# Summed parts turned in the last three of four state passes, six low tiles given to raw weights, and x1 added by identity products

### What is the reference?

```python
x = x + 0.5 * swiglu(rms_norm(x, ffn1_norm), ffn1_w_gate, ffn1_w_up, ffn1_w_down)
x = x + hybrid_mixer(rms_norm(x, mix_norm), w_in, ...)          # "x1" enters here
x = x + 0.5 * swiglu(rms_norm(x, ffn2_norm), ffn2_w_gate, ffn2_w_up, ffn2_w_down)
return rms_norm(x, final_norm)

# hybrid_mixer
z = h @ w_in                            # q, k, v | mLSTM q, k, v, o, i, f | gates g_a, g_m
y_a = sliding_window_attention(q_a, k_a, v_a, sinks) @ w_att
h_m = mlstm_chunkwise(q_m, k_m, v_m, i_m + b_i, f_m + b_f)      # chunks of 128
#   state before a chunk: a decayed sum over earlier tokens of v_t (outer) k_t,
#   and v = h @ w_v, so it is (sum over tokens of h_t (outer) k_t), then times w_v
y_m = (sigmoid(o_m) * rms_norm(h_m)) @ w_mlstm
y = sigmoid(g_a) * y_a + sigmoid(g_m) * y_m
return y @ w_out
```

### What was edited?

In passes 1 to 3 of the state sums, VectorE first adds the high and low tile of each of the six window tiles into the place of the high one (`x_sum`), in steps 2 to 11. Each step then has two transposes of the sum; ScalarE rounds the result to `ht_hi`, and VectorE subtracts it from the same result for `ht_lo`, so it now waits for ScalarE. The low tiles 0, 1, 4, 5, 6 and 7 become raw weight buffers from the second gate on; STATE_RAW is 4 from U_GM + 4 on and LAST_RAW 1, where they were 2 from U_GM and 4. Later buffers (`hm_hi`, `x2`, `gain` and others) move to other tiles; `hgain` is loaded by ScalarE's queue at k = 2 of the values.

`x1t` enters the sum in PSUM by two products with the identity before the output projection, and the last down projection adds on to the same PSUM, with the factor 1/2 put into the hidden rows. The last residual addition falls away; the squares and the last gain read PSUM. The last turn of the hidden rows stands two units later, and the output is split 384 to 640 columns, with one store on each of two queues.

```diff
-RAW, MID_RAW, KEYS_RAW, LATE_RAW, STATE_RAW, LAST_RAW = 4, 2, 1, 4, 2, 4
+RAW, MID_RAW, KEYS_RAW, TURNED_RAW, SUMMED_RAW, LATE_RAW, STATE_RAW, LAST_RAW = 4, 2, 1, 2, 4, 4, 4, 1
 KEYS_SLOT = RAW + MID_RAW
-LATE_SLOT = KEYS_SLOT + KEYS_RAW
+TURNED_SLOT = KEYS_SLOT + KEYS_RAW
+SUMMED_SLOT = TURNED_SLOT + TURNED_RAW
...
+TURN_LAST = 4
+LAST_ACT = 384
...
+SUMMED_PASS = 1
+SUM_STEPS = {2: 2, 4: 3, PRE: 4, PRE + 1: 5, PRE + 3: 6, PRE + 4: 7}
...
+        x_sum = region(ra_base, h_base)("x_sum", [P, KT, S])
...
+        for i, tile in enumerate((0, 1, 4, 5, 6, 7)):
+            w_raw.append(over_window(lo_tile + tile)(f"w_raw_window{i}", [P, D]))
...
-        for i, tile in enumerate((lo_tile + 2, lo_tile + 3, hi_tile + 4, hi_tile + 5, lo_tile + 4, lo_tile + 5)):
+        for i, tile in enumerate((lo_tile + 2, lo_tile + 3, hi_tile + 2, hi_tile + 3, hi_tile + 5)):
...
-                                   (LATE_RAW, U_ATT + 4, N_UNITS), (STATE_RAW, U_GM, N_UNITS),
+                                   (TURNED_RAW, U_GA, N_UNITS), (SUMMED_RAW, U_GA + 3, N_UNITS),
+                                   (LATE_RAW, U_ATT + 4, N_UNITS), (STATE_RAW, U_GM + 4, N_UNITS),
                                    (LAST_RAW, U_OUT, N_UNITS))
...
-            elif KEYS_SLOT <= raw(n) < LATE_SLOT:
+            elif TURNED_SLOT <= raw(n) < SUMMED_SLOT:
+
+                sp.wait_ge(b["h_cols"], PRE)
+                sp.wait_ge(b["own_lo"], 1)
+            elif SUMMED_SLOT <= raw(n) < LATE_SLOT:
+
+                sp.wait_ge(b["window_summed"], 2 + raw(n) - SUMMED_SLOT + 1)
...
+                                          start=(opens and k == 0 and i == 0), stop=(k == last and i == 2),
+                                          skip_group_check=not opens)
...
+        def summed(s):
+            return s // PRE >= SUMMED_PASS
+
+        def turned_sum(s):
+            return turned_hi if s % 2 == 0 else turned_lo
...
+            if summed(s):
+                pe.wait_ge(b["window_summed"], 2 * (p - SUMMED_PASS) + 2)
+            window = [(x_sum, turned_sum(s))] if summed(s) else [(ra_hi.bitcast(F32), turned_hi),
+                                                                 (ra_lo.bitcast(F32), turned_lo)]
+            for a, o in window:
                 for t in range(2):
-                    mm = nc.tensor.transpose(o[:, t * P:(t + 1) * P],
-                                             a[:, 2 * p + t, c * P:(c + 1) * P].bitcast(F32), ident[:])
+                    mm = nc.tensor.transpose(o[:, t * P:(t + 1) * P], a[:, 2 * p + t, c * P:(c + 1) * P], ident[:])
...
-            nc.scalar.copy(ht_hi[s % 2][:], turned_hi).then_inc(b["ht_hi"], 1)
+            nc.scalar.copy(ht_hi[s % 2][:], turned_sum(s) if summed(s) else turned_hi).then_inc(b["ht_hi"], 1)
...
+                    act.wait_ge(b["ml_scores"], 1)
+                    act.wait_ge(b["n_state"], 1)
+                    act.dma_start(hgain[:], head_gain).then_inc(s_hgain, 16)
...
-            nc.vector.tensor_copy(ht_lo[s % 2][:], turned_lo).then_inc(b["ht_lo"], 1)
+            if summed(s):
+                dve.wait_ge(b["ht_hi"], s + 1)
+                nc.vector.tensor_tensor(ht_lo[s % 2][:], turned_sum(s), ht_hi[s % 2][:].bitcast(F32),
+                                        ALU.subtract).then_inc(b["ht_lo"], 1)
+            else:
+                nc.vector.tensor_copy(ht_lo[s % 2][:], turned_lo).then_inc(b["ht_lo"], 1)
+
+        def dve_sum_window(dve, k):
+            if k == min(SUM_STEPS.values()):
+                dve.wait_ge(*done(U_O - 1))
+                dve.wait_ge(b["own_hi"], 1)
+                dve.wait_ge(b["own_lo"], 1)
+            nc.vector.tensor_tensor(x_sum[:, k, :], ra_hi[:, k, :].bitcast(F32), ra_lo[:, k, :].bitcast(F32),
+                                    ALU.add).then_inc(b["window_summed"], 1)
...
+                if s in SUM_STEPS:
+                    dve_sum_window(dve, SUM_STEPS[s])
...
-                    pair_products(pe, n, o[:, half * HALF:(half + 1) * HALF], hi, lo, 2 * u, KT - 1)
+                    pair_products(pe, n, o[:, half * HALF:(half + 1) * HALF], hi, lo, 2 * u, KT - 1, unit is ml_unit)
+
+            def open_residual(half):
+                c = slice(half * HALF, (half + 1) * HALF)
+                nc.tensor.matmul(ps[0][:, c], ident[:], x1t[:, c], start=True, stop=False, skip_group_check=True)
...
+            open_residual(0)
+            open_residual(1)
             pe.wait_ge(b["y_lo"], 1)
             pairs(out_unit, ps[0], y_hi, y_lo, 0, (0, 2))
...
-                    if half == 0 and u == 2:
+                    if half == 0 and u == TURN_LAST:
...
-                    pair_products(pe, n, ps[0][:, half * HALF:(half + 1) * HALF], f_hi, f_lo, 2 * u, FT - 1)
+                    pair_products(pe, n, ps[0][:, half * HALF:(half + 1) * HALF], f_hi, f_lo, 2 * u, FT - 1, False)
...
-                act.wait_ge(b["x3"], half + 1)
-                nc.scalar.activation(sil[half][:], x2[:, c], ACT.Square,
+                act.wait_ge(*done(U_D2 + FT // 2 * (half + 1) - 1))
+                nc.scalar.activation(sil[half][:], ps[0][:, c], ACT.Square,
                                      accum_out=one["ss2" if half else "ss3"][:]).then_inc(b["x3_squares"], 1)
-            act.wait_ge(b["x3_sum"], 1)
-            nc.scalar.activation(one["root2"][:], one["ss2"][:], ACT.Sqrt, bias=col[:, C_EPS:C_EPS + 1],
+            act.wait_ge(b["x3_mean"], 1)
+            act.wait_ge(b["x3_squares"], 2)
+            nc.scalar.activation(one["root2"][:], one["ss2"][:], ACT.Sqrt, bias=one["ss3"][:],
                                  scale=1.0 / D).then_inc(b["token_root"], 1)
 
             act.wait_ge(b["x3_gained"], 1)
             act.wait_ge(b["token_rstd"], 2)
-            nc.scalar.activation(o_t[:, 0:HALF], o_t[:, 0:HALF], ACT.Copy,
+            nc.scalar.activation(o_t[:, 0:LAST_ACT], o_t[:, 0:LAST_ACT], ACT.Copy,
                                  scale=one["rstd2"][:]).then_inc(b["out_a"], 1)
+            act.wait_ge(b["out_a"], 1)
+            act.dma_start(out[:, 0:LAST_ACT], o_t[:, 0:LAST_ACT]).then_inc(b["stored"], 16)
...
-                nc.vector.tensor_tensor(x2[:, c], ps[0][:, c], x1t[:, c], ALU.add).then_inc(b["x2"], 1)
+                nc.vector.tensor_copy(x2[:, c], ps[0][:, c]).then_inc(b["x2"], 1)
...
+            nc.vector.tensor_scalar(one["turn"][:], one["rstd2"][:], 0.5, None,
+                                    ALU.mult).then_inc(step, 1)
+            dve.wait_ge(step, steps.up())
...
-                                               one["rstd2"][:], sil[blk % 2][:, 0:width], ALU.mult,
+                                               one["turn"][:], sil[blk % 2][:, 0:width], ALU.mult,
...
-            def last_residual(half):
-                c = slice(half * HALF, (half + 1) * HALF)
-                dve.wait_ge(*done(U_D2 + FT // 2 * (half + 1) - 1))
-                nc.vector.scalar_tensor_tensor(x2[:, c], ps[0][:, c], 0.5, x2[:, c], ALU.mult,
-                                               ALU.add).then_inc(b["x3"], 1)
+            dve_splits(dve, U_D2 + TURN_LAST + 3, N_UNITS)
+
 
             def last_gained(half):
                 c = slice(half * HALF, (half + 1) * HALF)
-                dve.wait_ge(b["x3"], half + 1)
+                dve.wait_ge(b["x3_squares"], half + 1)
                 dve.wait_ge(s_gain, 16)
-                nc.vector.tensor_tensor(o_t[:, c], x2[:, c], gain[:, c], ALU.mult).then_inc(b["x3_gained"], 1)
-
-            last_residual(0)
-            split_lo(dve, N_UNITS - 1)
+                nc.vector.tensor_tensor(o_t[:, c], ps[0][:, c], gain[:, c], ALU.mult).then_inc(b["x3_gained"], 1)
+
             last_gained(0)
-            last_residual(1)
+            nc.vector.tensor_scalar(one["ss3"][:], one["ss3"][:], 1.0 / D, EPS, ALU.mult,
...
-                if n == U_V:
-
-                    sp.wait_ge(b["kh_step"], PRE)
-                    sp.wait_ge(b["own_lo"], 1)
-                    sp.dma_start(hgain[:], head_gain).then_inc(s_hgain, 16)
                 load_unit(sp, n)
 
-            sp.wait_ge(b["h_gated"], 1)
-            sp.dma_start(gain[:], final_gain).then_inc(s_gain, 16)
             for n in range(U_F2, N_UNITS):
+                if n == U_F2 + KT:
+                    sp.wait_ge(b["h_turned"], 1)
+                    sp.dma_start(gain[:], final_gain).then_inc(s_gain, 16)
...
```

More of the change, by code:

```diff
@@ L100 @@
 N_UNITS = U_D2 + FT
-RAW, MID_RAW, KEYS_RAW, LATE_RAW, STATE_RAW, LAST_RAW = 4, 2, 1, 4, 2, 4
+RAW, MID_RAW, KEYS_RAW, TURNED_RAW, SUMMED_RAW, LATE_RAW, STATE_RAW, LAST_RAW = 4, 2, 1, 2, 4, 4, 4, 1
 KEYS_SLOT = RAW + MID_RAW
-LATE_SLOT = KEYS_SLOT + KEYS_RAW
+TURNED_SLOT = KEYS_SLOT + KEYS_RAW
+SUMMED_SLOT = TURNED_SLOT + TURNED_RAW
+LATE_SLOT = SUMMED_SLOT + SUMMED_RAW
 STATE_SLOT = LATE_SLOT + LATE_RAW
 LAST_SLOT = STATE_SLOT + STATE_RAW
+OWN_SIGNALS = 17
 SLOTS, MID_SLOTS, LATE_SLOTS = 3, 2, 4
 AHEAD = 5
+TURN_LAST = 4
+LAST_ACT = 384
 PASSES = KT // 2
@@ L433, in hybrid_chunk @@
```

(87 more changed lines are left out.)

### Where does the old version spend its time?

One profiled execution on the slowest core, in us unless ns is written; L12 is line 12 of the kernel. 1 busy time (PEld: TensorE's weight loads), 2 busy tenths in 40 slices (PEclk: granted clock), 3 DMA queues, 4 the chain that ended last, 5 costly groups with the idle time before them and its releaser, 6 DMA issues. The chain is left out here.

```text
span 1055.5 us, 12315 instructions; the slowest of 8 cores (1047.4 to 1055.5 us)
## 1 busy us (share of the span) xinstructions
PE 1010.0 (96%) x4620; PEld 828.7 (79%) x4620; DVE 748.1 (71%) x929; ACT 512.2 (49%) x669; POOL 30.1 (3%) x22
## 2 busy tenths in 40 slices
PE   3888999999999999999999999999999999999996
PEld 1767788888888888888888888887778788878785
DVE  5798766766766766755464565878995666799886
ACT  5254444434434444442112114647755557778775
POOL 2000000000000000000000000000120000200000
PEclk9899999999999999999999999999999999999999
DMA  9014554355346434599997965433323334999995
GB/s 273 21 60 139 174 185 163 103 175 180 126 134 199 135 104 159 164 316 326 328 296 225 305 203 184 162 102 118 122 80 100 122 120 159 317 335 332 325 340 184
DMA packets 58067, 200.44 MB, mean 190 GB/s; under 512 B 6424, under 2 KB 6936, under 8 KB 58008
## 3 DMA queue, kind: packets, MB, share of 16 engines
q1 hardware_dynamic: 58008, 199.66, 58.7%
HBM read 159.26 MB, written 40.37 MB: 189 GB/s over the span
## 5 line engine op out<-in xcount | busy, mean ns | idle before, releaser
L1147 PE MATMUL ps<-b_op,w_hi 128*128 128x512 f32 x1232 | 384.6, 394 | 8.9 <-ACT gu L879 2.6
L1147 PEld LDWEIGHTS ps<-b_op,w_hi 128*128 128x128 f32 x1232 | 233.5, 190 | 60.0 <-issue 9.7
L1147 PE MATMUL ps<-b_op,w_lo 128*128 128x512 f32 x616 | 241.9, 393 | 0.0
L1448 PE MATMUL ps<-hid_in,w_hi 128*128 128x512 f32 x608 | 187.4, 389 | 0.3 <-DVE x L1460 0.3
L1147 PEld LDWEIGHTS ps<-b_op,w_lo 128*128 128x128 f32 x616 | 117.2, 190 | 24.7
L1448 PEld LDWEIGHTS ps<-hid_in,w_hi 128*128 128x128 f32 x608 | 114.0, 188 | 24.6 <-DVE x L1460 0.8
L1448 PE MATMUL ps<-hid_in,w_lo 128*128 128x512 f32 x304 | 118.3, 389 | 0.0
L816 ACT CAST w_hi<-w_raw 128x1024 fp32r<-128x1024 f32 (+1 forms) x54 | 55.2, 1021 | 116.2 <-PE ps L1147 81.1
L823 DVE TENSOR_TENSOR w_lo<-w_raw,w_hi 128x1024 fp32r<-128x1024 f32 (+1 forms) x54 | 63.8, 1182 | 55.2 <-ACT w_hi L816 55.2
L608 DVE TENSOR_TENSOR w_lo<-w_raw,w_hi 128x1024 fp32r<-128x1024 f32 x43 | 55.7, 1298 | 17.8 <-ACT w_hi L596 17.5
L1448 PEld LDWEIGHTS ps<-hid_in,w_lo 128*128 128x128 f32 x304 | 57.1, 188 | 11.7
(11 more groups left out here) (464 smaller groups left out, 1685.8 us busy)
## 6 DMA issues: line engine op xcount, KB each, us to landing
hidden_d<-store SPq DMA_DIRECT2D x76, 512.0 KB, 5.5
hid_in<-hidden_d SPq DMA_DIRECT2D x76, 512.0 KB, 6.1
w_raw<-w_stream SPq DMA_DIRECT2D x64, 512.0 KB, 6.8
w_raw_last<-w_stream SPq DMA_DIRECT2D x38, 512.0 KB, 17.6
w_raw_late<-w_stream SPq DMA_DIRECT2D x28, 512.0 KB, 17.6
w_raw<-up_stream SPq DMA_DIRECT2D x27, 512.0 KB, 4.5
up_raw<-up_stream SPq DMA_DIRECT2D x17, 512.0 KB, 4.6
xs<-x_t SPq DMA_DIRECT2D x8, 512.0 KB, 10.9
```

The costliest lines, as they stand in the source:

```text
L1147: mm = nc.tensor.matmul(out_t[:, g * HALF:(g + 1) * HALF], wt[n % SLOTS][:, w], b_op[j][:, hl, k, :], start=(opens and k == 0 and i == 0), ...
L1448: mm = nc.tensor.matmul(down_out(i, m), wt[n % SLOTS][:, w], h[:, hl, :], start=(p == 0 and a == 0), stop=(p == PAIRS - 1 and a == 2), ski ...
```

### How long did it take before?

| | us |
|---|---|
| median of 3 runs | 1058.26 (1057.99 to 1059.75) |
| profiled execution, its time | 1057.26 |
| its span, slowest core (core 7) | 1055.5 |
| spans of the 8 cores | 1047.4 to 1055.5 |

### What happened to the run time?

The edit hardly moved the run time (-0.36%).

| | before | after |
|---|---|---|
| median, us | 1057.99 | 1054.61 |
| span of the slowest core in the profile, us | 1055.5 | 1050.5 |
| median span of the 8 cores, us | 1052.1 | 1048.95 |

The ratio of the times is 0.9964, with a 95% interval of 0.9952 to 0.9976. The change makes the kernel faster by 0.36%, 3.4 us between the medians; 1052.5 us had been forecast. The same kernel beside another set of runs of before gave 0.9968 (0.9954 to 0.9981).

A forecast was written before the change was run, and what follows sets the result against it. TensorE was taken to set the pace in the state sums, and full DMA queues to bind from 910 us. Terms -4.6 + 2 - 3 + 1.7 - 1 = -4.9 us from 1058.26, with more for the slowest core, gave 1052.5 us (1046 to 1058).

The forecast's parts named there:

- The identity products: Two products of 512 columns, 0.86 us each, were estimated to cost 1.7 us together.
- slack queues: Less loaded DMA queues might gain the slowest core more; the forecast went from -4.9 us to 1052.5 us.
- Halving the turns: State sums: 21 of 28 steps lose half of a 0.44 us turn, taking 4.6 us off the path.
- the strongest rival: State sums: turn, ScalarE, VectorE chain no longer hidden, 0.5 us in 21 steps, about 1062 us; slower had chance 0.09.
- New waiting in the first steps: First steps of the state sums: two sums where VectorE is nearly full cost 2 us, with little later.
- DMA should stop binding: From 910 us on: six tiles fetched early, 9.5 us of transfer, exceed TensorE's 4.6 us idle; 3 us won.
- keep part of the gap open: From 910 us on: VectorE, busy 39.05 of 40.00 us, limits the gain from early tiles to 3 us.
- The end: Kernel's end: the 0.70 us residual addition leaves the chain and the sum of squares shortens, 1 us won.

The follow-up runs named there:

- both waits moved: The changed kernel without the buffer waiting for the turned mLSTM rows, its four late buffers opened six units later; ratio to before 0.9954 (0.9936 to 0.9971).

### Why the time fell by 3.4 us and not by 5.8

**What made it faster.** Mainly the state sums, in which 21 of 28 steps turn two blocks instead of four. With the turns and the raw weight buffers of before put back they took 85.7 us, or 87.2 on a core whose clock fell ahead of them; with the buffers alone put back, and in the changed kernel, they took 84.2 us on every core. That is 1.5 us, and 2.9 on cores with a fallen clock, such as the slowest core of the trace before (87.1 us). The time of the kernel with the old turns could not be read at the low clock of its runs, so the share in the time rests on these stretches. The new end gives 0.8 us (6.80 to 6.03 us behind the last product). From the second of the six turns of the hidden rows to the last product it was 1.1 us less in the two first traces (64.7 to 63.6 us), though that the six new buffers brought this is not shown. The identity products cost 1.3 us. On medians of the cores: -2.2 + 1.3 - 1.1 - 0.8 = -2.8 us, of a fall of the median span by 3.2 us; the times fell by 3.4 us. The rest is smaller than what executions differ by.

The forecast of 1052.5 us was a sum of -4.9 us and 0.9 us more for the slowest core, which was to gain from slack queues. Between the two traces the slowest core did gain more than the median, 5.0 us of span against 3.2, but 1.4 of them are a fallen clock in the trace before, which the sum did not have. So it is partly luck that the fall came this near: at full clock the four parts are -1.5 + 1.3 - 1.1 - 0.8 = -2.1 us.

**Halving the turns: right, and sized right.** 21 steps at 0.22 us, 4.6 us, were to leave the path. With sums in the last two of the four passes only, 14 steps, the part behind the turned keys fell from 72.3 to 69.35 us, 2.95 us or 0.21 us for each step: ScalarE's rounding and VectorE's subtraction behind it are hidden by a step's products, and the strongest rival, 0.5 us of waiting in each step, did not come.

**New waiting in the first steps: right in place, but 2.6 us instead of 2.** 2 us were forecast for the two sums that fall into steps where VectorE had 0.84 of 7.00 us left, and little behind them. From the norm-state product to the turned keys it became 2.2 us longer (13.37 to 15.54 us) although two of the shortened turns lie there, so 2.6 us were lost; with those two sums gone, and those two turns as before, it was 13.4 us again. Behind the turned keys 19 shortened turns brought 3.7 us (72.3 to 68.6) instead of 4.2, so 0.5 us were lost there. In all 3.1 of 4.6 us were given back, and shortening 14 steps with four sums is worth 1.45 us more than 21 with six (82.7 against 84.15 us).

**The fallen clock was not seen.** The row of 777 to 784 us showed a clock of 0.76, and the forecast did not ask what it cost. It was 1.4 us on four of eight cores: on one of them TensorE was busy for 1.93 of 3.00 us, then it was granted 0.50 for 3 us. What makes it fall stays open, as another core was as busy and kept its clock. With the sums a fallen clock cost nothing: the changed kernel took 84.2 us on the core that was granted 0.63 in those 3 us as on the others. The likely reason is that TensorE waits for VectorE there anyway: it was busy for 2.54 of these 3.00 us on a core at full clock and for 3.00 on the one at 0.63. This is how a change that puts waiting onto the same 10 us gained 2.9 us on the slowest core.

**DMA should stop binding: wrong.** The step that failed is that six tiles fetched early are six tiles of lead at the end. They were fetched early (DMA share 0.57 instead of 0.31 at 784 to 820 us, 49 loads instead of 44 by the end of the state sums), but loads are issued in order, and SyncE, which issues them, then stood 22.3 us (10.6 before) at a buffer that comes free late and 17.0 us (3.8 before) at the one that waits for the turned mLSTM rows. The queues ran dry (share 0.09 at 860 to 880 us) and by the turn of the mLSTM rows both kernels had issued 69 loads. Against the same kernel with the buffers of before, the six tiles of lead in what the queues had delivered were 2.6 at that turn and 0.1 at the second turn of y. In the end DMA was back in the chain with waits of 19 us, and the last products, from the second hidden turn on, took 63.6 us, 1.1 us less instead of 3. With that last buffer left out and the late ones opened six units later, 77 loads were issued by the turn of the mLSTM rows, the lead was still 6.2 tiles at the second hidden turn, and the same products took 59.7 us on all eight cores, with no DMA at the end of the slowest core's chain. That is 3.6 us less than the 63.3 us with the buffers of before beside it, and VectorE, which was to keep part of the gap open, did not. So the tiles can do what was forecast; their order in the queue undid it. That kernel gave part of it back ahead, 0.4 us in the median and up to 3.8 on one core between the state sums and the numerators, and its time, 0.9954 (0.9936 to 0.9971) of before, does not stand clear of the changed kernel's 0.9968 (0.9954 to 0.9981).

The page "Perfetto Trace Analysis" of the Trainium skill, in "DMA Instruction — HWDGE (DVE, Sync)", draws the wait for a semaphore in the issuing engine's sequencer, ahead of the making of descriptors. The trace agrees with it: the 17.0 us stand on SyncE's own queue, and no load behind was issued in them.

**The identity products: right.** 1.7 us were estimated from 256-column products of 0.43 us; the chain shows 1.72 us, of which 1.3 us lengthen the path (6.4 to 7.7 us between the two turns of y), so it seems that 0.4 us filled a wait that was there; TensorE waited 0.3 us for y in the trace before. The page "FP8 and Floating Point Precision" of the Trainium skill, in "TensorE Precision Notes", says that true FP32 takes four passes through the array. The trace is near that: 0.86 us for 512 columns, against 1.39 us for six 512-column products of rounded parts, 0.23 us each.

**The end: right in sign, 0.8 us instead of 1.** The residual addition of 0.70 us left the chain; the squares of 0.70 us and the gain product of 0.69 us that follow them stayed.

### What carries over to other kernels?

Loads issued in order are worth only what the first buffer that is not free lets through: before buffers are added, walk the list of loads and ask at which one the issuing engine will stand, and put a buffer that comes free late behind those that are free. An engine that is busy for 71% of the span, as VectorE was, may be full where the work is put; read the stretch, and do four of six operations rather than all if two fall where it is full. What a stretch costs on the slowest core may be a fallen clock, so read the granted clock by stretch and on every core before pricing it.

### What did the runs show of the hardware?

The load of `hgain` holds the queue of the engine that issues it for longer on ScalarE than on SyncE. SyncE issued it in the kernel before, in 0.37 to 0.38 us on each core. ScalarE, in the changed kernel, where SyncE stood still, took 2.0 to 2.7 us (start, us, line, operation; core 4):

```profile
874.64 2.07 ACTq L2187 DMA_DIRECT2D hgain<-head_gain  x1
```

With both waits moved, where SyncE issued loads at the same time, it took 3.1 to 3.9 us (core 5):

```profile
875.22 3.88 ACTq L2187 DMA_DIRECT2D hgain<-head_gain  x1
...
879.15 1.28 ACT L2191 ACTIVATE dmt<-dmt,cb 128x128 f32<-128x128 f32 x4 [1.95 <-issue]
```

In the second, ScalarE stood idle for 1.95 us behind the issue, and the last attention rows, and with them the attention projection, came later: on that core it was 38.7 us from the end of the state sums to the mLSTM numerators, where the changed kernel took 34.9. With the buffers of before, where SyncE issued loads there too, the same load took 3.1 to 3.6 us. That the loads of SyncE lengthen the issue was not tried by itself.
